# Weight pieces of 0.5 MB in transfers of 1 MB, split four halves ahead

### What does this kernel compute?

```python
h = rms_norm(x, norm1_g[l])
proj = jnp.einsum('bsd,de->bse', h, w_in[l])
...
a = pool_mixer(u, pool_w[l], pool_scale[l])
b = swa_sink_attention(q, k, v, q_norm_g[l], k_norm_g[l], sinks[l])
x = x + jnp.einsum('bse,ed->bsd', jnp.concatenate([a, b], axis=-1), w_out[l])
h2 = rms_norm(x, norm2_g[l])
hid = jnp.square(jax.nn.relu(jnp.einsum('bsd,df->bsf', h2, w_up[l])))
x = x + jnp.einsum('bsf,fd->bsd', hid, w_down[l])
```

### What does the change do?

Output and MLP pieces become 0.5 MB (two tiles), with half slots in the same memory: 16 raw halves and 12 high halves. Transfers stay 1 MB (two pieces) up to down block 6, and are 0.5 MB from there on. One count of high, low and used pieces now goes by halves everywhere. ScalarE and VectorE work four halves (2 MB) ahead of TensorE. The second transpose of x1 stands after the first half piece of the first up block, and the transposes of the hidden blocks at the same place of the stream as before. The host packs the weights in the new order.

```diff
-PIECES += [("O", half, dh, 4 * BANK) for dh in range(2) for half in (1, 0)]
-UP = lambda fb, kh: ("U", fb, kh, 4 * BANK)
-DOWN = lambda fb: [("D", fb, j, 2 * D) for j in range(2)]
-PIECES += [UP(0, 0), UP(1, 0), UP(0, 1), UP(1, 1), UP(2, 0), UP(2, 1)]
+PIECES += [("O", q, dh, 2 * BANK) for dh in range(2) for q in (2, 3, 0, 1)]
+UP = lambda fb, kh: [("U", fb, 2 * kh + j, 2 * BANK) for j in range(2)]
+DOWN = lambda fb: [("D", fb, f, D) for f in range(4)]
+PIECES += UP(0, 0) + UP(1, 0) + UP(0, 1) + UP(1, 1) + UP(2, 0) + UP(2, 1)
 for _fb in range(FB - 3):
-    PIECES += DOWN(_fb) + [UP(_fb + 3, 0), UP(_fb + 3, 1)]
-
-PIECES += DOWN(FB - 3) + [("D", FB - 2, j, D) for j in range(4)] + [("L", dh, j, 2 * BANK) for dh in range(2) for j in range(2)]
+    PIECES += DOWN(_fb) + UP(_fb + 3, 0) + UP(_fb + 3, 1)
+
+PIECES += DOWN(FB - 3) + DOWN(FB - 2) + [("L", dh, j, 2 * BANK) for dh in range(2) for j in range(2)]
...
-RAW, HIGH = 8, 6
-AHEAD = 3
+RAW, HIGH = 16, 12
+AHEAD = 4
 WHOLE = {AT["Q", j, 0] for j in range(4)}
-HALVED = {AT["O", 1, 0], AT["O", 0, 0]}
-
-RING_START = 3
+
+RING_START = 6
 FRONT_SLOT = [None] * LEADS + [(0, j * BANK) for j in range(4)] + [(1 + j // 2, j % 2 * 2 * BANK) for j in range(4)]
...
 def split_count(i):
 
-    return sum(1 for j in range(i + 1) if j not in WHOLE | HALVED)
-
-
-def slot_of(i, slots):
+    return sum(1 for j in range(i + 1) if j not in WHOLE)
+
+
+def place_of(i, units):
 
     if i < FRONT:
         return FRONT_SLOT[i]
-    return (RING_START + i - FRONT) % slots, 0
-
-
-def held_before(i, slots):
-
-    n = RING_START + i - FRONT - slots
+    unit = (RING_START + i - FRONT) % units
+    return unit // 2, unit % 2 * 2 * BANK
+
+
+def held_before(i, units):
+
+    n = RING_START + i - FRONT - units
     if n < 0:
         return None
-    return (AT["K", 3, 0], AT["P", 1, 0], AT["P", 3, 0])[n] if n < RING_START else i - slots
+    return (AT["K", 1, 0], AT["K", 3, 0], AT["P", 0, 0], AT["P", 1, 0], AT["P", 2, 0], AT["P", 3, 0])[n] if n < RING_START else i - units
+
+
+FIRST_SINGLE = AT["D", FB - 2, 0]
+
+
+def loads():
+
+    i = FRONT
+    while i < N_PIECES:
+        n = 2 if i < FIRST_SINGLE else 1
+        yield i, n
+        i += n
+
+
+LANDING, _times = {}, [0] * RAW
+for _i, _n in loads():
+    _unit = (RING_START + _i - FRONT) % RAW
+    _times[_unit] += 1
+    for _j in range(_i, _i + _n):
+        LANDING[_j] = _unit, 16 * _times[_unit]
...
-        raw = [place(f"raw{i}", [P, 4 * BANK]) for i in range(RAW)]
-        low = [place(f"low{i}", [P, 4 * BANK], F32R, where=ring_at + i * 4 * 4 * BANK) for i in range(RAW)]
-        high = [place(f"high{i}", [P, 4 * BANK], F32R) for i in range(HIGH)]
+        raw = [place(f"raw{i}", [P, 4 * BANK]) for i in range(RAW // 2)]
+        low = [place(f"low{i}", [P, 4 * BANK], F32R, where=ring_at + i * 4 * 4 * BANK) for i in range(RAW // 2)]
+        high = [place(f"high{i}", [P, 4 * BANK], F32R) for i in range(HIGH // 2)]
...
-            def load_piece(i):
+            def load_front(i):
                 src = w_d[OFFSETS[i]:OFFSETS[i + 1]].rearrange("(p n) -> p n", p=P)
-                if i < FRONT:
-                    sp.dma_start(raw_of(i), src).then_inc(front_in[i], 16)
-                    return
-                if held_before(i, RAW) is not None:
-
-                    sp.wait_ge(w_used, held_before(i, RAW) + 1)
-                sp.dma_start(raw_of(i), src).then_inc(w_in[slot_of(i, RAW)[0]], 16)
+                sp.dma_start(raw_of(i), src).then_inc(front_in[i], 16)
+
+            def load_units(i, n):
+                src = w_d[OFFSETS[i]:OFFSETS[i + n]].rearrange("(p n) -> p n", p=P)
+                if held_before(i + n - 1, RAW) is not None:
+
+                    sp.wait_ge(w_used, held_before(i + n - 1, RAW) + 1)
+                dest = raw_of(i) if n == 1 else in_pair(i)
+                sp.dma_start(dest, src).then_inc(w_in[LANDING[i][0]], 16)
 
             for j in range(LEADS):
                 sp.dma_start(lead[j], lead_d[j]).then_inc(lead_in[j], 16)
             for i in range(LEADS, FRONT - 1):
-                load_piece(i)
+                load_front(i)
             sp.dma_start(tables, tables_d).then_inc(tables_in, 16)
-            for i in range(FRONT - 1, FIRST_MLP):
-                load_piece(i)
+            load_front(FRONT - 1)
+            for i, n in loads():
+                if i < FIRST_MLP:
+                    load_units(i, n)
             sp.dma_start(x_tok, x_d).then_inc(x_tok_in, 16)
-            for i in range(FIRST_MLP, N_PIECES):
-                load_piece(i)
+            for i, n in loads():
+                if i >= FIRST_MLP:
+                    load_units(i, n)
             for n, (_h, a, b, _bank) in enumerate(OUT_PARTS):
                 sp.wait_ge(out_ready, n + 1)
                 sp.dma_start(y_d[:, a:b], x1[:, a:b]).then_inc(stored, 16)
...
             def rectify(fb):
-                sc.wait_ge(w_used, done("U", fb, 1))
+                sc.wait_ge(w_used, done("U", fb, 3))
...
-            half_high(12, 0)
+            high_part(12)
             exponentials(0)
             exponentials(1)
             copy_u_own()
-            half_high(13, 0)
+            high_part(13)
             copy_pT(0)
             copy_u_halo()
             copy_pT(1)
-            half_high(12, 1)
+            high_part(14)
             copy_pooled()
-            half_high(13, 1)
+            high_part(15)
             b_high()
             a_high()
-            high_part(14)
-            high_part(15)
             high_part(16)
             high_part(17)
-            x1T_high(0)
             high_part(18)
             high_part(19)
+            high_part(20)
+            high_part(21)
+            high_part(22)
+            high_part(23)
+            x1T_high(0)
+            high_part(24)
+            high_part(25)
+            high_part(26)
+            high_part(27)
             square_x1()
             x1T_high(1)
             for n in range(FIRST_MLP, N_PIECES):
-                if n + AHEAD > FIRST_MLP + 3:
+                if n + AHEAD > FIRST_MLP + 7:
                     high_part(n + AHEAD)
                 kind, fb, kh, _w = PIECES[n]
-                if kind == "U" and kh == 1:
+                if kind == "U" and kh == 3:
                     rectify(fb)
                 if n in TRANSPOSE_AFTER:
                     hT_high(TRANSPOSE_AFTER[n])
...
             softmax_tail(0)
             softmax_tail(1)
-            half_low(12, 0)
-            half_low(13, 0)
-            half_low(12, 1)
-            half_low(13, 1)
+            low_part(12)
+            low_part(13)
+            low_part(14)
+            low_part(15)
             b_low()
             a_low()
-            low_part(14)
-            low_part(15)
+            low_part(16)
+            low_part(17)
+            low_part(18)
+            low_part(19)
             add_x1(0)
-            low_part(16)
+            low_part(20)
+            low_part(21)
             x1T_low(0)
             add_x1(1)
-            low_part(17)
-            low_part(18)
+            low_part(22)
+            low_part(23)
+            low_part(24)
+            low_part(25)
             x1T_low(1)
             for n in range(FIRST_MLP, N_PIECES):
-                low_part(n + AHEAD)
+                if n + AHEAD > FIRST_MLP + 5:
+                    low_part(n + AHEAD)
                 if n in TRANSPOSE_AFTER:
                     hT_low(TRANSPOSE_AFTER[n])
...
-                i = AT["O", half, dh]
-                hi, lo = blocks(i, BANK)
                 if (half, dh) == (1, 0):
                     pe.wait_ge(b_hi, 1)
                     for n in range(4):
-                        if n % 2 == 0:
-                            pe.wait_ge(half_lo[i], n // 2 + 1)
-                        nc.tensor.matmul(bank[X1_B[dh]], abT_hi[:, 4 + n, :], hi[:, n, :], start=n == 0, stop=False)
-                        nc.tensor.matmul(bank[X1_B[dh]], abT_hi[:, 4 + n, :], lo[:, n, :], start=False, stop=False)
+                        i = AT["O", 2 + n // 2, dh]
+                        weights_ready(i)
+                        hi, lo = blocks(i, BANK)
+                        nc.tensor.matmul(bank[X1_B[dh]], abT_hi[:, 4 + n, :], hi[:, n % 2, :], start=n == 0, stop=False)
+                        nc.tensor.matmul(bank[X1_B[dh]], abT_hi[:, 4 + n, :], lo[:, n % 2, :], start=False, stop=False)
                     pe.wait_ge(b_lo, 1)
                     for n in range(4):
-                        last = nc.tensor.matmul(bank[X1_B[dh]], abT_lo[:, 4 + n, :], hi[:, n, :], start=False, stop=False)
-                    last.then_inc(w_used, 1)
+                        hi, lo = blocks(AT["O", 2 + n // 2, dh], BANK)
+                        last = nc.tensor.matmul(bank[X1_B[dh]], abT_lo[:, 4 + n, :], hi[:, n % 2, :], start=False, stop=False)
+                        if n % 2:
+                            last.then_inc(w_used, 1)
                     return
```

(76 more changed lines are left out.)

### What does the profiler show before the change?

One profiled execution on the slowest core, in us unless ns is written; L12 is line 12 of the kernel. 1 busy time (PEld: TensorE's weight loads), 2 busy tenths in 40 slices (PEclk: granted clock), 3 DMA queues, 4 the chain that ended last, 5 costly groups with the idle time before them and its releaser, 6 DMA issues.

```text
span 153.1 us, 2207 instructions; the slowest of 8 cores (150.2 to 153.1 us)
## 1 busy us (share of the span) xinstructions
PE 142.1 (93%) x675; PEld 109.2 (71%) x675; DVE 115.1 (75%) x116; ACT 108.4 (71%) x134; POOL 16.3 (11%) x29
## 2 busy tenths in 40 slices
PE   5779899799999999999999999998799989899992
PEld 1133598488788878888888878786588767678892
DVE  0046898668789989999879478779668886896971
ACT  3053868769999799799673985785786696895800
POOL 6000052981000006000000000000000000000000
PEclk9999999999999999999999999999999999999999
DMA  3989999999999999999999999999999999987003
GB/s 83 217 283 290 348 324 323 340 332 327 338 330 345 342 321 330 362 317 321 349 312 334 357 325 336 321 336 332 342 345 325 327 334 307 356 254 256 17 12 130
DMA packets 8219, 45.48 MB, mean 297 GB/s; under 512 B 912, under 2 KB 1168, under 8 KB 4112
## 3 DMA queue, kind: packets, MB, share of 16 engines
q1 hardware_dynamic: 8208, 45.34, 90.1%
HBM read 44.81 MB, written 0.52 MB: 296 GB/s over the span
## 4 chain that ended last, share of the span: by engine, by line
PE 43%; DMA 30%; ACT 9%; DVE 7%; issue 5%; POOL 2%; SPq 1%; DVEq 0%; ACTq 0%; POOLq 0%
DMA raw<-w 22%; PE bank L758 13%; PE bank L760 12%; PE bank L759 12%; DMA lead_s<-lead 8%; DVE low L543 4%; ACT high L358 3%; ACT scores L437 2%; PE bank L804 1%; POOL q_r L322 1%; POOL k_r L322 1%; ACT high L365 1%; PE bank L942 1%; SPq L293 1%; PE bank L829 1%
## 5 line engine op out<-in xcount | busy, mean ns | idle before, releaser
L543 DVE TENSOR_TENSOR low<-raw,high 128x2048 fp32r<-128x2048 f32 (+2 forms) x46 | 85.0, 1872 | 15.7 <-ACT high L358 15.6
L358 ACT ACTIVATE high<-raw 128x2048 fp32r<-128x2048 f32 (+2 forms) x46 | 71.6, 1581 | 18.3 <-DMA raw<-w 18.2
L758 PE MATMUL bank<-high,hT_hi 128*128 128x512 f32 (+1 forms) x68 | 26.2, 385 | 2.1 <-DVE low L543 2.1
L758 PE MATMUL bank<-high,x1T_hi 128*128 128x512 f32 x64 | 26.1, 407 | 0.4 <-DVE low L543 0.4
L760 PE MATMUL bank<-high,hT_lo 128*128 128x512 f32 (+1 forms) x68 | 25.7, 378 | 0.0
L759 PE MATMUL bank<-low,hT_hi 128*128 128x512 f32 (+1 forms) x68 | 25.6, 377 | 0.0
L760 PE MATMUL bank<-high,x1T_lo 128*128 128x512 f32 x64 | 25.1, 392 | 0.0
L759 PE MATMUL bank<-low,x1T_hi 128*128 128x512 f32 x64 | 25.0, 390 | 0.0
L758 PEld LDWEIGHTS bank<-high,hT_hi 128*128 128x128 f32 x68 | 12.8, 188 | 6.2 <-issue 4.1
L758 PEld LDWEIGHTS bank<-high,x1T_hi 128*128 128x128 f32 x64 | 12.0, 188 | 4.3 <-issue 1.9
L760 PEld LDWEIGHTS bank<-high,hT_lo 128*128 128x128 f32 x68 | 12.8, 188 | 2.4
(11 more groups left out here) (117 smaller groups left out, 165.0 us busy)
## 6 DMA issues: line engine op xcount, KB each, us to landing
raw<-w SPq DMA_DIRECT2D x32, 1024.0 KB, 16.3
raw<-w SPq DMA_DIRECT2D x12, 512.0 KB, 13.5
lead_s<-lead SPq DMA_DIRECT2D x3, 704.0 KB, 10.5
raw<-w SPq DMA_DIRECT2D x4, 256.0 KB, 12.9
lead_s<-lead SPq DMA_DIRECT2D x1, 721.0 KB, 6.6
x_tok<-x SPq DMA_DIRECT2D x1, 512.0 KB, 27.2
tables_s<-tables SPq DMA_DIRECT2D x1, 480.0 KB, 16.4
y<-x SPq DMA_DIRECT2D x1, 256.0 KB, 2.6
```

What stands on the lines that cost most here:

```text
L358: nc.scalar.activation(hi_of(i), raw_of(i), ACT.Copy).then_inc(w_hi, 1)
L543: nc.vector.tensor_tensor(out=lo_of(i), in0=raw_of(i), in1=hi_of(i).bitcast(F32), op=ALU.subtract).then_inc(w_lo, 1)
L758: nc.tensor.matmul(out, a_hi, b_hi, start=first, stop=False)
```

### How fast was the old version?

| | |
|---|---|
| time, median of 2 runs | 155.2 us (154.64 to 155.76) |
| profiled execution, its own time | 154.64 us |
| its span on the slowest core | 153.1 us (the 8 cores: 150.2 to 153.1) |
| TensorE busy | 142.1 us, 93% |
| VectorE busy | 115.1 us, 75% |
| ScalarE busy | 108.4 us, 71% |
| bytes moved by the core's DMA | 45.48 MB |
| idle of ScalarE before the high copy, for the transfer | 15.9 us, 15 times |
| idle of TensorE before the first pass, for the low part | 2.5 us, 4 times |
| granted TensorE clock | 1.0 in all 40 slices |

### What was expected?

The weight stream sets the pace, and the end hangs on how soon TensorE can multiply the last piece it waits for; starting 2.1 us earlier gives 155.2 - 2.1 = 153.1 us, range 151.8 to 155.2 us.

### Faster or slower?

The edit saved 1.3% of the run time.

The kernel after takes 152.74 us (median of 11 runs) against 154.80 us (median of 10 runs) for the kernel before timed beside it: a ratio of 0.9865, 95% interval 0.983 to 0.990, or 2.1 us less. It is a gain of 1.3%, clear of the measurement, and under 2%. Nine of the 11 runs took 152.41 to 153.98 us and the ratio goes by them; in the other two, of 168.76 and 169.39 us, the four cores of one die had a mean clock of only 0.82 to 0.93.

A forecast was written before the change was run, and what follows sets the result against it.

The forecast's parts named there:

- The sum, 155.2 - 2.1 = 153.1 us: Whole kernel: first half ready about 2.3 us after its copy starts, so TensorE starts and the kernel ends 2.1 us earlier.
- After it TensorE runs without a gap: Kernel end: TensorE's last wait for a split piece ends at 133.04 us, then it runs gap-free (10.00 of 10 us).
- Landing times before the end do not move: Weight stream: transfers keep 1 MB and full pace, so pieces land when they did before; no change in time.
- The split hardly costs more: ScalarE and VectorE: total work hardly grows, 2 x 0.97 against 1.92 us and 2 x 1.15 against 2.29 us.
- The last issues come earlier and remove nothing more: Stream end: half slots bring forward the last four issues, spread over 9.54 us, keeping the split ahead; no further gain.
- The way to the other side, a lead of 2 MB that lets ScalarE's waits through: Eight blocks: ScalarE's waits reach TensorE, 0.4 us each, giving 156.3 us, or over 158 us if doubled; over 2% slower: 0.04.

### Why was the prediction right, and the step of it that missed?

**The main cause.** Splitting in halves brings TensorE from 4.48 us to 2.53 us behind the start of the copy of the last 1 MB transfer, and everything behind that point takes the same time (15.1 and 15.2 us on the slowest cores), so the kernel ends about 2 us sooner. All eight cores of the kernel before take 19.5 to 19.6 us from that copy to the last addition, all eight of the kernel after 17.7 to 18.2 us. On kernels made lighter by two of twelve matmuls per MB, splitting this one transfer whole again, with the same slots, issues and lead, cost 2.1 us of 150.2 by the ratios and 2.2 us by the medians. In those kernels 0.9 to 1.4 us of it is the longer way to TensorE, less than the 1.6 to 1.9 us expected. On four of eight cores a further 1.4 to 1.6 us is a stretch at half clock behind the longer idle time. The kernels before and after show no low clock between 15 and 148 us, on any core, so by their traces the gain there is the shorter way. No part of the change was taken back alone from the kernel after at full clock, so what half slots, the shorter lead and the new order add is not isolated.

**The sum, 155.2 - 2.1 = 153.1 us: right in size, with luck in one step.** TensorE was to start 2.3 us after the copy, in place of 4.45 us; it took 2.53 us against 4.48 us, 1.95 us less. The time fell by 2.1 us, from 154.80 to 152.74 us.

**"After it TensorE runs without a gap": this step missed.** The prediction took the wait that ends at 133.04 us, for the first half of down block 5, as the last one that counts, and moved all behind it forward by 2.1 us. That no gap follows is true of the kernel before; it doesn't carry over to the kernel after. In the kernel after, TensorE starts on that piece at 129.89 us, 3.15 us sooner: its transfer also landed 1.23 us sooner on this core (the copy starts at 127.36 us in place of 128.59 us). TensorE then runs dry again and waits 0.90 us for the next transfer, the last of 1 MB; three other cores wait 0.20 to 0.48 us there. In the kernel before the two were nearly tied: VectorE ends the low part of that next transfer at 133.43 + 2.29 = 135.72 us, and TensorE, busy up to there, starts on it at 135.89 us. A wait that is almost nil in the chain became the one that binds. The sum held because this transfer has the same two steps on its way and, on the slowest core, lands within 0.16 us of where it did, so it gives back the same 2 us. The prediction hadn't looked at it, and that part is luck.

**"Landing times before the end do not move": true of one transfer only.** The copy of the last 1 MB transfer starts at 131.41 us before and at 131.25 us after on the slowest cores, but that of the transfer before it, from which the sum was made, at 128.59 and 127.36 us. On the mean of the eight cores the last 1 MB transfer is copied 0.6 us later after (129.5 and 130.1 us), and their mean span falls by 1.2 us, not by 2.

**The split hardly costs more: right.** Two half copies take 2.01 us against 1.92 us whole, two half subtractions 2.36 us against 2.29 us. The Trainium skill, "Perfetto Trace Analysis", section "Optimizing Scalar/DVE Operations", says that where ScalarE or VectorE is not saturated but causes bubbles on other engines, breaking up instructions may let the work be completed sooner. By that rule, the trace agrees: both are busy at most 77% of the span, and the price was 0.09 and 0.07 us per MB.

**The last issues come earlier and remove nothing more: borne out by the traces, not isolated.** The last transfer of weights is issued at about 139.3 us before and 124.0 us after (the group of 16 issues runs from 91.99 us for 47.29 us, and from 90.87 us for 33.16 us). TensorE waits for no piece behind the last 1 MB transfer in either kernel, on the slowest core; one other core of the kernel after waits once, 0.30 us. A kernel in halves with whole slots at the end was timed only on chips that held cores at 0.81 of the clock, without the kernel after beside it, and doesn't isolate it.

**The way to the other side, a lead of 2 MB that lets ScalarE's waits through: it didn't come.** In the kernel after TensorE waits four times for a low part behind 60 us, 1.7 us in all, as often as before (2.5 us). Only where TensorE was made lighter did such a wait show, 0.25 to 0.28 us for the piece whose copy stands behind the ReLU and the square. With whole pieces it may be another matter: four cores that ran at full clock from 67 us on had a mean span of 151.7 us with every transfer split whole at a lead of 2 MB, against 149.9 us for the kernel before, with its lead of 3 MB; the lead is a possible cause of these 1.8 us, not a shown one. Whether a lead of 3 MB would be better still for halves stays open. The one kernel that had it showed a mean span of 149.9 us on those cores, and waits of 0.5 to 0.9 us for a hidden block near 141 us.

**What stays open.** On chips that granted 0.81 of the clock for long stretches, the kernel with every 1 MB transfer split whole again took 0.995, 1.000 and 1.007 of the time of the kernel before. On the slowest cores TensorE waits for nothing behind 60 us there, so little of the gain should be left, but the kernel after itself wasn't timed on them.

### What carries over to other kernels?

In a stream that feeds TensorE through two more engines, the end is set by the last landing that TensorE waits for, plus one pass of each engine over one piece. Halve the piece that the engines work on; the transfer can stay whole (333 GB/s from 120 to 135 us after, 327 before; halving it as well wasn't tried). It took 2 us off this kernel for 0.16 us of extra work per MB on engines that had room. Before you move everything behind a wait forward, look for the next landing that would then bind: here its low part was ready only 0.17 us before TensorE used it, and only because it had the same way to go and landed when it did before did the sum hold.

### What was not expected of the hardware?

An idle stretch of TensorE near the end can cost twice. With one transfer split whole on the lighter kernel, TensorE idled 2.0 to 2.6 us on all eight cores before its first matmul on it. On four of them (idle 2.15 to 2.56 us) the granted clock then fell to 0.50 to 0.57 in the lowest window of 2 us and was back at 1.0 some 3 us later, and on the other four (idle 2.03 to 2.48 us) it stayed at 1.0, so the length of the stretch alone doesn't decide it. It cost 1.4 to 1.6 us each time. The Trainium skill, "TensorE: Matmul & The Clock Gate", Part 1, says that the clock has 1.2 GHz as its idle level and that activity releases it; the level seen agrees.

From one set of runs to another the time differs by more than the change is worth: the kernel before takes 154.8 us and 151.9 us in the two sets at full clock, and 162.2 to 165.6 us in those with cores at 0.84 to 0.94.
